# The prompt's sparse attention in one stage, with values as the stationary side and the sums divided into the turned output

## The diff under test

All four tiles' heads run in a single stage, 32 heads in one sequence, where turning keys and queries comes first. Values are multiplied per group of four heads of one key-value head, with 64 columns of values as the stationary side and two heads' turned weights (256 columns) moving, so that the output comes out turned. The row sums' reciprocals are spread over diagonals by VectorE (`weigh`), and a product with ones (`norm`) brings them to every partition of a second bank; VectorE copies the output and multiplies it by that bank (`finish`). The stage that turned the output is gone. Removed lines, which are those of `sparse_block` and the old `sparse_prompt` above, are left out.

```diff
--- before.py
+++ after.py
@@ -1182,121 +1182,184 @@
                 sp.wait_ge(stored, 6 * 16)
 
 
...
+def sparse_prompt(g, l, d, oat, pens, pool_work):
 
     nc = g.nc
...
+    N = TT * AH
+    LEAD = 4
     with ExitStack() as ctx:
         def sb(name, *shape):
             return ctx.enter_context(g.buffer(name, shape, FP32))
         kT = sb("kT", HD, KV, T)
...
+        qT_last = sb("qT", HD, 2, AH, P)
+        pen0 = sb("pen0", P, P)
+        nm = sb("nm", P, N)
+        sums = sb("sums", P, N)
+        idle = Carver(g.ht[:].rearrange("p k n -> p (k n)"))
+        qT_first = idle.take(2, AH, P)[0:HD]
+        pr = idle.take(3, T)
+        spread = idle.take(2, 4, P)
+        pT = Carver(g.wb[:].rearrange("p a k n -> p (a k n)")[:, KD * 512:2 * KD * 512]).take(2, TT, 2, 2, P)
+        place = {0: pen0[:], **pens}
+        def qT(qt):
+            return (qT_first, qT_last[:])[qt // 2][:, qt % 2]
+        def width(i):
+            return (i // AH + 1) * P
+        with stage(g, "turned", "copied_v", "copied_a", "vec", "multiplied", "shifted", "exped", "p_turned", "p_back", "summed",
+                   "weighed", "normed", "out_done") as (
+                       block, turned, copied_v, copied_a, vec, multiplied, shifted, exped, p_turned, p_back, summed,
+                       weighed, normed, out_done):
+            @block.gpsimd
+            def _(pool):
+                for part in range(TT):
+                    pool_work(pool, part)
             @block.tensor
             def _(pe):
...
+                def turn_q(qt, first):
+                    for h in range(AH):
+                        last = nc.tensor.transpose(g.ps[0:HD, first + h // 4, (h % 4) * P:(h % 4 + 1) * P],
+                                                   g.nat[:, qt, N_Q + h * HD:N_Q + (h + 1) * HD], g.ident)
+                    last.then_inc(turned, 1)
+                for n in range(KV):
                     for t in range(TT):
...
+                        last = nc.tensor.transpose(g.ps[0:HD, n, t * P:(t + 1) * P],
+                                                   g.nat[:, t, N_K + n * HD:N_K + (n + 1) * HD], g.ident)
+                last.then_inc(turned, 1)
+                for qt in range(TT - 1):
+                    turn_q(qt, 2 + 2 * qt)
+                pe.wait_ge(copied_v, 1)
+                turn_q(TT - 1, 0)
+                pe.wait_ge(copied_a, 1)
+                def scores(i):
+                    W = width(i)
+                    if i == 0:
+                        pe.wait_ge(copied_a, 4)
+                        pe.wait_ge(copied_v, 2)
+                    nc.tensor.matmul(g.ps[:, i % 4, 0:W], qT(i // AH)[:, i % AH, :], kT[:, i % AH // (AH // KV), 0:W],
+                                     start=True, stop=True).then_inc(multiplied, 1)
+                def values(G):
+                    qt, kv = G // KV, G % KV
+                    if kv == 0 and qt > 0:
+                        pe.wait_ge(out_done, qt)
+                    pe.wait_ge(p_back, 4 * G + 4)
+                    c0 = N_V + kv * HD
+                    for half in range(2):
+                        for k in range(qt + 1):
+                            last = nc.tensor.matmul(g.ps[half * HD:(half + 1) * HD, 6, kv * 2 * P:(kv + 1) * 2 * P],
+                                                    g.nat[:, k, c0:c0 + HD],
+                                                    pT[:, G % 2, k, half].rearrange("p j n -> p (j n)"),
+                                                    start=(k == 0), stop=(k == qt))
+                    last.then_inc(summed, 1)
+                def norm(qt):
+                    pe.wait_ge(weighed, qt + 1)
+                    for half in range(2):
+                        last = nc.tensor.matmul(g.ps[half * HD:(half + 1) * HD, 7, :], g.ones[:, 0:HD],
+                                                spread[:, half].rearrange("p j n -> p (j n)"), start=True, stop=True)
+                    last.then_inc(normed, 1)
+                for i in range(LEAD):
+                    scores(i)
+                for i in range(N):
+                    pe.wait_ge(exped, i + 1)
+                    if i >= 2:
+                        pe.wait_ge(p_back, i - 1)
+                    for k in range(i // AH + 1):
+                        last = nc.tensor.transpose(g.ps[:, 4 + i % 2, k * P:(k + 1) * P], pr[:, i % 3, k * P:(k + 1) * P], g.ident)
+                    last.then_inc(p_turned, 1)
+                    if i + LEAD < N:
+                        scores(i + LEAD)
+                    if i % 4 == 0 and i > 0:
+                        values(i // 4 - 1)
+                    if i % AH == 2 and i > AH:
+                        norm(i // AH - 1)
+                values(N // 4 - 1)
+                norm(TT - 1)
+            @block.scalar
+            def _(act):
+                for qt in range(TT):
+                    if qt == 1:
+                        continue
+                    act.wait_ge(turned, qt + 2)
+                    for b in range(2):
+                        last = nc.scalar.copy(qT(qt)[:, 4 * b:4 * b + 4, :].rearrange("p h n -> p (h n)"),
+                                              g.ps[0:HD, ((2 + 2 * qt) % 8) + b, :])
+                    last.then_inc(copied_a, 1)
+                act.sem_inc(copied_a, 1)
+                def exp(i):
+                    W = width(i)
+                    act.wait_ge(shifted, i + 1)
+                    nc.scalar.activation(pr[:, i % 3, 0:W], pr[:, i % 3, 0:W], ACT.Exp, bias=nm[:, i:i + 1],
+                                         accum_out=sums[:, i:i + 1]).then_inc(exped, 1)
+                def back(i):
+                    W, G = width(i), i // 4
+                    act.wait_ge(p_turned, i + 1)
+                    if G >= 2 and i % 4 == 0:
+                        act.wait_ge(summed, G - 1)
+                    nc.scalar.copy(pT[:, G % 2, 0:i // AH + 1, i % 2, i % 4 // 2, :],
+                                   g.ps[:, 4 + i % 2, 0:W].rearrange("p (k n) -> p k n", n=P)).then_inc(p_back, 1)
+                exp(0)
+                for i in range(1, N):
+                    exp(i)
+                    back(i - 1)
+                back(N - 1)
 
             @block.vector
             def _(dve):
...
+                step = in_order(dve, vec)
+                step(nc.vector.tensor_scalar(pen0[:], g.iota512[:, 0:P], g.tpos[:, 0:1], -1.0e30, ALU.is_gt, ALU.mult))
+                dve.wait_ge(turned, 1)
+                for n in range(KV):
+                    last = nc.vector.tensor_copy(kT[:, n, :], g.ps[0:HD, n, :])
+                last.then_inc(copied_v, 1)
+                dve.wait_ge(turned, 3)
+                for b in range(2):
+                    last = nc.vector.tensor_copy(qT(1)[:, 4 * b:4 * b + 4, :].rearrange("p h n -> p (h n)"), g.ps[0:HD, 4 + b, :])
+                last.then_inc(copied_v, 1)
+                def shift(i):
+                    W = width(i)
+                    dve.wait_ge(multiplied, i + 1)
+                    if i >= 3:
+                        dve.wait_ge(p_turned, i - 2)
+                    step(nc.vector.scalar_tensor_tensor(pr[:, i % 3, 0:W], g.ps[:, i % 4, 0:W], HD ** -0.5, place[i // AH],
+                                                        ALU.mult, ALU.add))
+                    nc.vector.tensor_reduce(nm[:, i:i + 1], pr[:, i % 3, 0:W], AX.X, ALU.max, negate=True).then_inc(shifted, 1)
+                def weigh(qt):
+                    mine = sums[:, qt * AH:(qt + 1) * AH]
+                    dve.wait_ge(exped, (qt + 1) * AH)
+                    if qt > 0:
+                        dve.wait_ge(normed, qt)
+                    step(nc.vector.reciprocal(mine, mine))
+                    nc.vector.tensor_tensor(spread, g.ident.unsqueeze(1).unsqueeze(1).to_broadcast([P, 2, 4, P]),
+                                            mine.rearrange("p (j a) -> p a j", a=2).unsqueeze(3).to_broadcast([P, 2, 4, P]),
+                                            ALU.mult).then_inc(weighed, 1)
+                def finish(qt):
+                    out = oat[:, :, qt * P:(qt + 1) * P]
+                    dve.wait_ge(summed, 2 * qt + 2)
+                    step(nc.vector.tensor_copy(out, g.ps[:, 6, :].rearrange("p (j n) -> p j n", n=P)))
+                    dve.wait_ge(normed, qt + 1)
+                    nc.vector.tensor_tensor(out, out, g.ps[:, 7, :].rearrange("p (j n) -> p j n", n=P),
+                                            ALU.mult).then_inc(out_done, 1)
+                for i in range(N):
+                    shift(i)
+                    if i % AH == 3 and i > AH:
+                        weigh(i // AH - 1)
+                    if i % AH == 6 and i > AH:
+                        finish(i // AH - 1)
+                weigh(TT - 1)
+                finish(TT - 1)
 
 
 def softmax_rows(g, rows, width, s, small, sem_names=("vec", "exped")):
```

(13 more changed lines are left out.)

## The computation

```python
def sparse_attend(q, ks, vs, valid):
    B, Q, H, HD = q.shape
    qg = q.reshape(B, Q, KV_HEADS, H // KV_HEADS, HD)
    s = jnp.einsum('bqngd,bqknd->bqngk', qg, ks).astype(F32) * (HD ** -0.5)
    s = jnp.where(valid[:, :, None, None, :], s, -jnp.inf)
    p = jax.nn.softmax(s, axis=-1).astype(vs.dtype)
    o = jnp.einsum('bqngk,bqknd->bqngd', p, vs)
    return o.reshape(B, Q, H * HD)

def dsa_prompt(q, k, v, qi, ki, wi, topk):
    ...
    def one_block(args):                      # 128 queries: one tile
        qb, qib, wib, t0 = args
        tpos = t0 + jnp.arange(Q_BLOCK)
        visible = kpos[None, :] <= tpos[:, None]
        score = jnp.where(visible[None], index_scores(qib, ki, wib), -jnp.inf)
        _, sel = lax.top_k(score, topk)
        valid = sel <= tpos[None, :, None]
        return sparse_attend(qb, k[bidx, sel], v[bidx, sel], valid)
```

## Baseline

| what | value |
|---|---|
| measured time, median of 3 | 6253.05 us (6244.45 to 6254.01) |
| the profiled execution, its own time | 6253.8 us |
| span of the profiled execution | 6252.0 us |
| TensorE busy (PE), weight loads (PEld) | 5380.5 us (86%), 4254.3 us (68%) |
| VectorE, ScalarE, GpSimd busy | 2870.8, 1405.0, 376.9 us |
| mean granted TensorE clock | 0.901 |
| prompt's sparse attention, first layer | 763 to 897 us |
| same, second layer | about 3,110 us later |

### Profiler output for the unedited kernel

How to read it: one execution, slowest core, us unless ns; L and a number is a source line. 1 busy time by engine, 2 the same in 40 slices (tenths; PEclk the granted TensorE clock), 3 DMA queues, 4 the chain that set the end, 5 groups by cost and what they waited for, 6 DMA issues and landing times. The chain is left out here.

```text
span 6252.0 us, 69474 instructions
## 1 busy us (share of the span) xinstructions
PE 5380.5 (86%) x24390; PEld 4254.3 (68%) x24390; DVE 2870.8 (46%) x6568; ACT 1405.0 (22%) x2240; POOL 376.9 (6%) x406
## 2 busy tenths in 40 slices
PE   7697578679999999999877975686699999999997
PEld 4467445447788888888744774445487888888886
DVE  0477431111577784444305764211115778844443
ACT  1020120121233433222200201102112333422222
POOL 6110010000100000000060100000000000000000
PEclk9898658779999999999988986598799999999998
DMA  3220101122544456555422201011225444565553
GB/s 108 57 57 1 33 17 54 54 68 89 184 142 142 167 190 212 195 197 191 130 90 58 52 1 36 27 47 48 101 76 179 142 142 162 188 227 193 193 195 124
DMA packets 353399, 713.85 MB, mean 114 GB/s; under 512 B 58105, under 2 KB 172618, under 8 KB 350474
## 3 DMA queue, kind: packets, MB, share of 16 engines
q1 hardware_dynamic: 334794, 605.92, 29.6%
q10 hardware_dynamic: 2304, 67.11, 2.5%
q0 software_dynamic: 16064, 37.82, 2.0%
HBM read 565.51 MB, written 145.20 MB: 114 GB/s over the span
## 5 line engine op out<-in xcount | busy, mean ns | idle before, releaser
L2574 PE MATMUL ps<-hh,uh 128*128 128x512 f32 x2048 | 827.9, 404 | 0.0
L2574 PE MATMUL ps<-hh,ul 128*128 128x512 f32 x2048 | 803.4, 392 | 0.0
L2574 PE MATMUL ps<-hl,uh 128*128 128x512 f32 x2048 | 802.1, 392 | 0.0
L2456 DVE TENSOR_TENSOR vl<-vraw,vh 128x1024 fp32r<-128x1024 f32 x256 | 313.6, 1225 | 759.0 <-ACT vh L2554 759.0
L2659 PE MATMUL ps<-vh,zh 128*128 128x512 f32 x2048 | 633.4, 391 | 7.1 <-DVE zl L2459 7.1
L2659 PE MATMUL ps<-vl,zh 128*128 128x512 f32 x2048 | 632.5, 390 | 0.0
L2659 PE MATMUL ps<-vh,zl 128*128 128x512 f32 x2048 | 632.5, 390 | 0.0
L2554 ACT CAST vh<-vraw 128x1024 fp32r<-128x1024 f32 x256 | 270.0, 1055 | 959.8 <-PE ps L2659 938.0
L2284 DVE TENSOR_TENSOR ul<-raw,uh 128x1024 fp32r<-128x1024 f32 x256 | 313.0, 1223 | 357.9 <-PE ps L2574 355.1
L2659 PEld LDWEIGHTS ps<-vh,zh 128*128 128x128 f32 x2048 | 386.0, 189 | 87.9 <-issue 7.9
L2574 PEld LDWEIGHTS ps<-hh,ul 128*128 128x128 f32 x2048 | 387.0, 189 | 83.3
(11 more groups left out here) (536 smaller groups left out, 6906.6 us busy)
## 6 DMA issues: line engine op xcount, KB each, us to landing
raw<-peer_ut SPq DMA_DIRECT2D x256, 512.0 KB, 3.7
vraw<-peer_v SPq DMA_DIRECT2D x256, 512.0 KB, 3.3
acts<-ht SPq DMA_DIRECT2D x256, 256.0 KB, 2.2
gates<-gates_out ACTq DMA_DIRECT2D x16, 4096.0 KB, 13.5
gt<-gates SPq DMA_DIRECT2D x64, 1024.0 KB, 7.8
acts<-acts SPq DMA_DIRECT2D x256, 256.0 KB, 3.5
wb<-w_in SPq DMA_DIRECT2D x8, 2048.0 KB, 8.5
wb<-peer_wq SPq DMA_DIRECT2D x8, 2048.0 KB, 8.0
```

The costliest lines, as they stand in the source:

```text
L2456: nc.vector.tensor_tensor(vlow[:, w, :], vraw[:, w % 2, :], value(vhigh[:, w, :]), ALU.subtract).then_inc(v_low, 1)
L2574: last = nc.tensor.matmul(g.ps[:, A_BANK + slot % 2, :], u, h2[y][:, k, :], start=(k == 0 and m == 0), stop=(k == KD - 1 and m == 2))
```

## On the chip

The kernel now needs 1.6% less time.

The kernel after the change takes 6155.35 us (median of 8 runs, 6149.43 to 6157.9), against 6253.53 us for the kernel before in the same comparisons. The ratio is 0.9843, with a 95% interval of 0.9832 to 0.9853: 98 us faster. The profiled execution of after is not one of these eight and a little shorter than all of them (6148.94 us, its span 6146.9 us).

What follows compares the result with a forecast made beforehand. TensorE at its lower clock was taken to bound both layers' sparse stage; 19 us less per layer gives 6215 us, and full clock during values and division 25 us more per layer, so about 6170 us, range 6110 to 6225 us.

Steps and rivals of the forecast that it cites:

- TensorE bounds the stretch: Sparse stage of both layers: TensorE bounds it at its lower clock, busy 108.2 of 130 us at 0.51.
- Removed breaks: Sparse stage: five of seven stage changes, turning of keys alone and final output turning (3.74 us behind idle 2.07 us) go.
- low-clock sum: TensorE per layer: 107 us plus some 8 us for head and tail, against 134 us; 19 us less.
- The cost of the new products: Values and division on TensorE: values 36 us a layer, as against 39 us; the division adds 14 us.
- The low-clock time, 6215 us: Whole kernel if TensorE's clock stays low: 19 us less per layer, 38 us in all, 6215 us.
- Which part gets the full clock: Values and division, streaming 128 rows: clock up for about these 50 us, halving them, 25 us more per layer.
- The slower case: Division and output-bank wait in TensorE's queue stall later tiles 8 to 10 us; layers lose 5 us: 6263 us; slower 0.03.

## Review

### Why the prediction was right, and where it was not

**The outcome and its main cause.** 6170 us was forecast with a range of 6110 to 6225 us, and 6155.35 us was measured, 98 us below before. The cause is that TensorE, which bounded this stretch at its low clock, got less to wait for and less to do, and only then a faster clock. In the first layer the stretch fell from 135.4 to 85.2 us: TensorE's busy time went from 111.1 to 76.0 us and its waits from 24.0 to 6.4 us (1.3 us of each stand just ahead of the stretch), while the time behind its last product grew from 1.5 to 4.2 us. Three steps lead there, the first two of them with TensorE nearly always at 0.50:

| kernel | stretch, first layer | step | clock |
|---|---|---|---|
| before | 135.4 us | | 0.50 from 768 to 897 us |
| one stage, values in the old shape, output turned at the end | 113.8 us | 21.6 us: 15.4 us of waits, 6.0 us of busy time | 0.50 from 772 to 860 us |
| one stage, new products, values dealt out over four heads | 98.9 us | 14.9 us: chiefly the shape of values and output | 0.50 from 772 to 845 us |
| after | 85.2 us | 13.7 us: chiefly the earlier clock | 1.00 from 808.8 us, but for 833 to 836 us |

The table takes one path: with the new products alone, still in a stage per tile, the stretch was 101.8 us and the kernel 65 us faster, and with the single stage alone 43 us faster. Together that would be 108 us, the two together give 98 us. The third step also holds the different place of the values, so the clock's share is at most about that much; the same kernel with its values dealt out took 98.9 us where its clock rose 83 us after the start and 83.3 us where it rose after 53 us: 15.6 us, which is about the same size.

**TensorE bounds the stretch: right.** Where the clock was low it was busy for all of it after the change, 32.00 of 32 us from 776 to 808 us, with VectorE at 15.1 us and ScalarE at 10.5 us. The Trainium skill ("TensorE: Matmul & The Clock Gate", section "What's actually happening") says that "the default state is throttled, and activity releases the throttle"; the trace agrees so far as the clock fell back after the stage, from 0.80 between 844 and 848 us, where TensorE was busy for 0.19 us, to 0.50. It doesn't agree for the busy stretch: in the single stage with the old values TensorE was busy for 81.00 of 81 us and still at 0.50, and the measurement decides.

**Removed breaks: right, and sized about right.** The prediction counted the stage changes and the last turning in its low-clock sum without a figure of their own; with the old values its other terms leave some 24 us for what the single stage alone removes. Measured were 21.6 us with the last turning kept: TensorE's waits fell from 24.0 us before to 8.6 us in that kernel (6.4 us after the change), and its busy time by 6.0 us, half of it because the queries were turned while the clock was up (3.7 us and not 6.7 us), which the prediction did not name.

**The cost of the new products: wrong, by half.** The step that failed is "at the scores' pace, 3.5 ns per column, values become 10,240 columns, 36 us a layer", with 14 us for the division. Products into columns 0 to 63 and 64 to 127 of the array run side by side. At the low clock, eight records of values took 1.98 us, and 3.67 us when both halves were written to the same partitions; four records of the division took 1.97 us, and 3.67 us so. In the layer that ran at 0.50 until 845 us, values and division took 18.6 and 6.9 us of TensorE: 25.5 us, half of the 50 us. The Trainium skill states this ("TensorEngine Tiling (Array Packing)", section "Key Properties"): different tiles of the array can load weights and multiply in parallel. The trace agrees.

**The low-clock time, 6215 us: too high, chiefly for that reason.** The layer that ran at 0.50 until 845 us took 98.9 us, 36.5 us less than before and not 19 us less, and twice that from 6253 us is 6180 us.

**Which part gets the full clock: wrong.** The prediction had it for the values and the division, in every tile, 25 us per layer. In fact the values of tiles 0 and 1 and the division of tile 0 ran at 0.50, and from 808.8 us, in tile 2, nearly everything ran at 1.00, the scores with 64 rows too. The gain from it was about 14 us per layer and not 25 us. The products were priced too dear, which made the low-clock gain 17.5 us per layer too small, and the clock's gain was put 11 us too high. That these two errors cancelled in large part was luck: the forecast time was better than its steps.

**Where the rest of the full clock went.** After the change the clock was up for some 32 of the last 35 us of TensorE's work, but only in the first 22 us was TensorE busy throughout (20.75 of 21 us from 809 to 830 us). From the same score product in tile 2 to the same transposes in tile 3, after took 22.8 us (807.97 to 830.74 us) and the kernel with its values dealt out, nearly all at the low clock, 39.9 us (806.75 to 846.69 us): 17 us. In the last 14 us TensorE was busy for 11.1 us, since a group's values there wait for VectorE to free the output bank (1.3 us) and the last heads for ScalarE, and from those transposes to the end of the output after took 14.3 us where the other took 11.3 us: 3 us given back.

**The slower case** (stalls of the division and of the output bank, 8 to 10 us per tile) did not come: the wait for the output bank was 1.5 us in the whole stretch, in 2 waits, and the division's product waited for nothing that the profile shows.

### What to carry to other kernels

Price a product by what can run beside it, not by its columns alone: two products with 64 stationary columns that write different halves of the partitions cost about as much as one (8 records at the low clock in 1.98 us, against 3.67 us in the same half), though in a group with more records less was gained (12 records at full clock in 2.00 us, against 2.80 us); why stays open. Where TensorE bounds a stretch at 0.50, list its waits, its work and its clock as three terms, and read the granted clock after the change in every stretch: the kernel with both halves in the same partitions, whose values took 3.67 us and not 1.98 us in a group of tile 1, measured 6156.83 us beside 6155.35 us, because its clock rose sooner. A total that doesn't move is then no proof that nothing changed.

### What the runs showed of the hardware that was not expected

- With the old values in a single stage TensorE was busy without a pause for 81 us at a granted clock of 0.50, among it 5.39 us of products with 128 rows and 64 moving columns each, on end. The clock rose only at about 860 us, 97 us after the start of the stretch, behind 6.93 us of such products and a group of transposes. With the new products in a single stage it rose 32 to 83 us after the start.
- With a group multiplied twice (3.73 us of values on end) the granted clock rose behind these values, 35 us after the start in both layers; after the change, where they took 1.98 us, it rose 46 us after the start in both. With both halves in the same partitions it rose behind 3.67 us of values in the first layer, and behind 3.67 us of the division's product in the second; but in the first layer the same product of the division, also 3.67 us, wasn't followed by a rise for another 9 us. With the values dealt out over four heads the clock rose 83 us after the start of the stretch in one layer and 53 us after it in the other. What decides between two layers with the same instructions stays open.
- At the junction of the last values and the last division, the division's first record starts at 842.31 us and values' records follow at 842.52 and 842.95 us (x1, x2 and x1 in the lines), although the division stands behind all values in the program: by these records the two halves of the array went on by themselves.

```profile
842.31 0.64 PE L1264 MATMUL ps<-ht,tables 128*64 128x512 f32 x1
842.52 0.59 PE L1254 MATMUL ps<-wb,nat 128*64 128x256 f32 x2
842.79 0.59 PE L1264 MATMUL ps<-ht,tables 128*64 128x512 f32 x1
842.95 0.38 PE L1254 MATMUL ps<-wb,nat 128*64 128x256 f32 x1
```
